# SSD layer: convolution taps read PSUM, weight high halves move to ScalarE, four row buffers, first weight splits ahead of the layer barrier

## The diff under test

Five things change.

1. `tile_in` becomes one ScalarE instruction from PSUM to `s_xc` (640 columns, tap 1 with bias). VectorE's three other taps read the projected tile in PSUM, each in two instructions (512 and 128 columns, the ends cut short where the tap reaches over). TensorE takes a bank pair again only when the last tap is done (`s_conved`). `s_raw` is gone.
2. In the groups, the high half of a weight unit is a ScalarE copy (`high`), and GpSimd does the low half only (`low`), after it.
3. Four row buffers instead of three. GpSimd masks chunks 0 to 3 ahead of the group, VectorE only chunk 4. The rows of chunk 3 are loaded with the first three.
4. Order: ScalarE's SiLU of the fourth tile moves behind `turned(1)` of the next group; on TensorE `outer(0)` and `outer(1)` come ahead of `inner(2)`, `inner(3)` moves from q = 4 to the end of q = 3, `inner(4)` from q = 5 to q = 4; on VectorE `weights(3)` comes ahead of `outer(2)`.
5. At the start of layers 1, 2 and 3 GpSimd splits what fits in the ring (two slabs, or three units) before it enters the barrier. In layer 0 the barrier stays first.

```diff
             def tile_in(n, count, g, conv):
                 act.wait_ge(S["s_pj_done"], count + 1)
-                if n > 2:
-                    act.wait_ge(S["s_conved"], 4 * g + conv - 1)
-                raw = s_raw[:, conv % 2]
-                act.activation(raw[:, RAW_LAT:RAW_LAT + LAT], src(n)[:, 0:LAT], ACT.Copy)
-                act.activation(raw[:, RAW_CTX:RAW_CTX + CTX], src(n)[:, LAT:TOK], ACT.Copy).then_inc(S["s_pj_read"], 1)
-                act.wait_ge(S["s_pj_read"], count + 1)
-                act.activation(s_xc[:, conv], raw[:, 0:CONV], ACT.Identity,
-                               bias=pcol(col("ssd_conv_b") + conv_tile(conv, g)),
-                               scale=pcol(col("ssd_conv_w") + conv_tile(conv, g))).then_inc(S["s_tap0"], 1)
+                act.activation(s_xc[:, conv], src(n), ACT.Identity, bias=pcol(col("ssd_conv_b") + conv_tile(conv, g)),
+                               scale=pcol(col("ssd_conv_w", 32) + conv_tile(conv, g))).then_inc(S["s_tap0"], 1)
+            def high():
+                u, _, full, _ = slabs.take(TILE)
+                act.wait_ge(w_loaded[u // 2][u % 2], full[0])
+                act.activation(unit(w_hi, u), unit(ring, u), ACT.Copy).then_inc(S["s_w_high"], 1)
...
-                for tt in range(LC):
-                    turned(tt)
+                turned(0)
+                turned(1)
+                silu(g, 3)
+                turned(2)
+                turned(3)
...
                 gate(1)
-                for tt in range(3):
-                    exps(tt)
+                if last < 2:
+                    high()
+                exps(0)
+                exps(1)
+                if last < 2:
+                    high()
+                exps(2)
...
-            def taps(n, g):
+            def taps(n, g, at):
+                src = wide(big(at % 2))
                 dve.wait_ge(S["s_tap0"], 4 * g + n + 1)
-                for k in range(1, CW):
-                    ins = dve.scalar_tensor_tensor(out=s_xc[:, n], in0=s_raw[:, n % 2, k:k + CONV],
+                for k in (0, 2, 3):
+                    off = k - 1
+                    for s in range(2):
+                        c = seg(s)
+                        out_at = slice(max(c.start, c.start - off), min(c.stop, c.stop - off))
+                        ins = dve.scalar_tensor_tensor(out=s_xc[:, n, out_at], in0=src[:, out_at.start + off:out_at.stop + off],
...
                 outer(0)
                 outer(1)
-                ssd_mask(dve, dve_t, g, 3)
-                ssd_mask(dve, dve_t, g, 4)
+                weights(3)
                 outer(2)
                 outer(3)
-                weights(3)
+                ssd_mask(dve, dve_t, g, LC)
                 if last < 2:
-                    taps(1, g + 1)
-                weights(4)
+                    taps(1, g + 1, IN + 3)
+                weights(LC)
...
-                        steps((1, [(inner, 2)]), (2, [(outer, 0)]), (3, [(outer, 1)]), (5, [(outer, 2)]), (7, [(outer, 3)])),
-                        steps((3, [(inner, 3)])),
-                        steps((1, [(inner, 4)]))]
+                        steps((1, [(outer, 0)]), (2, [(outer, 1)]), (3, [(inner, 2)]), (5, [(outer, 2)]), (6, [(outer, 3)]),
+                              (7, [(inner, 3)])),
+                        steps((6, [(inner, 4)])),
+                        steps()]
                 for q, between in enumerate(plan):
-                    n = IN + PER * g + q
                     if q < (2 if last == 2 else PER):
-                        pe.wait_ge(S["s_pj_read"], n - 1)
+                        if q in (2, 3):
+                            pe.wait_ge(S["s_pj_read"], 2 * g + q)
+                        else:
+                            pe.wait_ge(S["s_conved"], 4 * g + (3, 4, 0, 0, 5, 6)[q])
...
+                def low(q):
+                    u, _, _, _ = slabs.take(TILE)
+                    pool.wait_ge(S["s_w_high"], PER * g + q + 1)
+                    pool.tensor_tensor(unit(w_lo, u), unit(ring, u), unit(w_hi, u).bitcast(F32), ALU.subtract
+                                       ).then_inc(w_split, 1)
...
                 if last < 2:
-                    split_tile(pool)
+                    low(4)
                     if last < 1:
-                        split_tile(pool)
-                    for tt in range(3):
+                        low(5)
+                    for tt in range(LC):
                         ssd_mask(pool, pool_t, g + 1, tt)
...
-                fence(pool, "pool")
+                if l == 0:
+                    fence(pool, "pool")
+                    mla_splits(pool, 0, 2)
+                elif l % 3 == 0:
+                    mla_splits(pool, 0, 2)
+                    fence(pool, "pool")
+                elif l % 3 == 1:
+                    ssd_first_splits(pool)
+                    fence(pool, "pool")
+                else:
+                    split_slab(pool, n=16)
+                    split_slab(pool)
+                    fence(pool, "pool")
```

More of the change, by code:

```diff
@@ L946, in mla_in_dve, with mla_splits @@
                 dve.tensor_tensor(lo, x, hi.bitcast(F32), ALU.subtract).then_inc(y_split, 1)
-        def mla_splits(pool):
-            for s in range(MLA_IN):
+        def mla_splits(pool, first, end):
+            for s in range(first, end):
                 split_slab(pool, (7, 7) if s == KEY_SLAB else HALVES)
@@ L1514, in silu @@
                 act.activation(s_xc[:, conv], s_xc[:, conv], ACT.Silu).then_inc(S["s_x_ready"], 1)
-            act.wait_ge(zeroed, 2)
+            for s in range(MLA_IN):
+                slabs.take((7, 7) if s == KEY_SLAB else HALVES)
+            for _ in range(PAIRS):
+                slabs.take(PAIR_DMAS)
+            for _ in range(D_MODEL // (SLAB // KD)):
+                slabs.take(HALVES)
+            slabs.take(TILES2)
+            slabs.take((0,))
+            for _ in range(7):
+                slabs.take(TILE)
             act.wait_ge(small_loaded, 64)
@@ L1577, in body @@
                 for c in range(2):
-                    for s, part in ((0, slice(0, LAT)), (1, slice(C_CTX, CONV))):
-                        ins = act.activation(y_tile(g, c)[:, seg(s)], s_xc[:, c, part], ACT.Copy, scale=s_dcol[:, bass.ds(2 * g + c, 1)])
-                    ins.then_inc(S["s_dx_done"], 1)
+                    act.activation(y_tile(g, c), s_xc[:, c], ACT.Copy, scale=s_dcol[:, bass.ds(2 * g + c, 1)]
+                                   ).then_inc(S["s_dx_done"], 1)
                 gate(1)
-                for tt in range(3):
-                    exps(tt)
+                if last < 2:
+                    high()
+                exps(0)
+                exps(1)
+                if last < 2:
+                    high()
+                exps(2)
                 act.wait_ge(S["s_fin_done"], g + 1)
@@ L1596, in body @@
                     tile_in(IN + 4, at + 4, g + 1, 2)
+                    high()
                     silu(g + 1, 2)
                     tile_in(IN + 5, at + 5, g + 1, 3)
+                    if last < 1:
+                        high()
                 for c in range(2):
@@ L1762, in ssd_pool @@
                                ).then_inc(small_loaded, 16)
[L1763 removed]
             pool.memset(s_acc, 0.0).then_inc(zeroed, 1)
[L1765 to L1767 removed]
+            for _ in range(5):
                 split_tile(pool)
[L1769 to L1770 removed]
+            pool.wait_ge(zeroed, 1)
+            for tt in range(LC):
                 ssd_mask(pool, pool_t, 0, tt)
             def body(g, u, last):
+                def low(q):
[3 more added lines that the diff above has]
+                                       ).then_inc(w_split, 1)
                 def add(n):
@@ L1784, in body @@
                 if last < 2:
-                    for _ in range(3):
-                        split_tile(pool)
+                    for q in range(3):
+                        low(q)
                 add(0)
@@ L1789, in body @@
                 if last < 2:
-                    split_tile(pool)
+                    low(3)
                 add(2)
@@ L2362, in ml_pool @@
             split_slab(pool)
-            split_slab(pool)
             with pool.Fori(0, ML_HEADS) as h:
```

93 lines of the change are left out of this document (45 added, 48 removed).

## The computation

```python
z, xbc, dt = jnp.split(h @ w_in, [SSD_INNER, SSD_INNER + SSD_CONV_DIM], axis=-1)
xbc = jax.nn.silu(centred_dwconv(xbc, conv_w, conv_b))      # 4 taps: -1, 0, +1, +2; each sequence alone
...
lmat = jnp.exp(jnp.where(tri, seg, -jnp.inf))               # per head, 128 x 128 in a chunk
mm = cb[..., None] * lmat * dt
y = einsum(mm, xg) + einsum(cc, hg) * exp(acs)              # inside a chunk, and from the carried state
...
y = rmsnorm((y_f + flip(y_b) + d_skip * xs) * silu(z), norm_g) @ w_out
```

## Baseline

| what | value |
|---|---|
| median of three runs | 3089.72 us (3083.28 to 3095.95) |
| the profiled execution: its own time | 3089.62 us |
| its span in the profile | 3088.1 us |
| TensorE matmuls busy | 2656.2 us, 86% of the span |
| VectorE busy | 1333.6 us, 43% |
| ScalarE busy | 930.6 us, 30% |
| GpSimd busy | 1387.8 us, 45% |
| SSD layer in the span | from about 602 us (end of layer 0's output product) to about 1402 us |

### Its profile

One profiled execution on the slowest core, in us unless ns is written; L12 is line 12 of the kernel. 1 busy time (PEld: TensorE's weight loads), 2 busy tenths in 40 slices (PEclk: granted clock), 3 DMA queues, 4 the chain that ended last, 5 costly groups with the idle time before them and its releaser, 6 DMA issues.

```text
span 3088.1 us, 43112 instructions
## 1 busy us (share of the span) xinstructions
PE 2656.2 (86%) x15831; PEld 2194.0 (71%) x15831; DVE 1333.6 (43%) x1764; ACT 930.6 (30%) x1797; POOL 1387.8 (45%) x863
## 2 busy tenths in 40 slices
PE   5998897878888888596899899899899597988878
PEld 3975665767777787595884884784794496966657
DVE  4244444278777787512313412412412304255552
ACT  3233433134444444302321221221221202344421
POOL 2523323456666664450531741740641463534442
PEclk8999999889999999696899999999999898999989
DMA  5254353343333332321121221221220322211011
GB/s 212 69 164 125 106 152 129 83 83 96 100 100 96 96 96 76 92 86 45 42 77 41 70 77 41 69 77 31 74 83 14 102 85 69 58 27 22 26 48 61
DMA packets 315654, 247.02 MB, mean 80 GB/s; under 512 B 63454, under 2 KB 291344, under 8 KB 313972
## 3 DMA queue, kind: packets, MB, share of 16 engines
q1 hardware_dynamic: 309040, 211.69, 24.0%
q10 hardware_dynamic: 2404, 21.22, 1.7%
q0 software_dynamic: 4064, 12.05, 1.6%
HBM read 220.69 MB, written 24.22 MB: 79 GB/s over the span
## 4 chain that ended last, share of the span: by engine, by line
PE 68%; DVE 15%; issue 7%; ACT 5%; POOL 3%; DMA 1%; POOLq 1%; SPq 0%; DVEq 0%; ACTq 0%
PE ps L247 14%; PE ps L248 13%; PE ps L249 13%; PE ps L2118 4%; PE ps L1021 3%; DVE room L1628 3%; PE ps L1052 2%; PE ps L2129 2%; PE ps L2062 2%; PE ps L1035 2%; PE ps L2078 2%; DVE xT L564 2%; PE ps L1000 1%; POOL w_hi L269 1%; DVE room_r L664 1%
## 5 line engine op out<-in xcount | busy, mean ns | idle before, releaser
L247 PE MATMUL ps<-h_hi,w_hi 128*128 128x320 f32 x1744 | 581.3, 333 | 96.4 <-DVE h_lo L571 59.3
L249 PE MATMUL ps<-h_hi,w_lo 128*128 128x320 f32 x1744 | 553.3, 317 | 5.4 <-issue 5.4
L248 PE MATMUL ps<-h_lo,w_hi 128*128 128x320 f32 x1744 | 554.1, 318 | 0.0
L247 PE MATMUL ps<-room_r,w_hi 128*128 128x320 f32 (+1 forms) x1280 | 416.3, 325 | 65.3 <-DVE room_r L664 37.0
L269 POOL TENSOR_TENSOR w_hi<-ring,ones 128x1024 fp32r<-128x1024 f32 (+1 forms) x142 | 280.8, 1978 | 407.6 <-DMA ring<-in_mla_w_in_dram 87.2
L247 PEld LDWEIGHTS ps<-h_hi,w_hi 128*128 128x128 f32 x1744 | 342.7, 196 | 117.0 <-issue 88.7
L248 PE MATMUL ps<-room_r,w_hi 128*128 128x320 f32 (+1 forms) x1280 | 409.1, 320 | 0.0
L249 PE MATMUL ps<-room_r,w_lo 128*128 128x320 f32 (+1 forms) x1280 | 408.9, 319 | 0.0
L270 POOL TENSOR_TENSOR w_lo<-ring,w_hi 128x1024 fp32r<-128x1024 f32 (+1 forms) x142 | 351.1, 2473 | 11.1
L248 PEld LDWEIGHTS ps<-h_lo,w_hi 128*128 128x128 f32 x1744 | 343.1, 197 | 0.6
L249 PEld LDWEIGHTS ps<-h_hi,w_lo 128*128 128x128 f32 x1744 | 341.6, 196 | 0.0
(11 more groups left out here) (340 smaller groups left out, 4679.5 us busy)
## 6 DMA issues: line engine op xcount, KB each, us to landing
ring<-in_ssd_w_in_dram SPq DMA_DIRECT2D x48, 512.0 KB, 4.1
ring<-in_ml_w_in_dram SPq DMA_DIRECT2D x48, 512.0 KB, 4.6
room<-acs_rows SPq DMA_DIRECT2D x80, 256.0 KB, 5.4
ring<-in_mla_w_in_dram SPq DMA_DIRECT2D x24, 512.0 KB, 4.8
hT<-in_ada_w_dram SPq DMA_DIRECT2D x8, 1536.0 KB, 7.0
yT<-in_ada_w_dram SPq DMA_DIRECT2D x8, 1536.0 KB, 11.2
x_rows<-xT ACTq DMA_DIRECT2D x8, 1280.0 KB, 8.1
xT<-x_rows ACTq DMA_DIRECT2D x4, 2560.0 KB, 9.1
```

The costliest lines, as they stand in the source:

```text
L247: pe.matmul(dst, a_hi, b_hi, start=start, stop=False)
L248: pe.matmul(dst, a_hi, b_lo, start=False, stop=False)
L249: return pe.matmul(dst, a_lo, b_hi, start=False, stop=stop)
```

## On the chip

Change in run time: -3.6%.

| | before | after |
|---|---|---|
| median of the runs, us | 3086.65 (4 runs, 3083.28 to 3095.95) | 2977.89 (4 runs, 2976.36 to 2978.19) |
| ratio, 95% interval | | 0.9642 (0.9619 to 0.9665) |
| span of the profiled execution, us | 3088.1 | 2976.1 |
| mean granted clock | 0.925 | 0.941 |

The change gives 109 us, or 3.6%. Forecast were 84, a time of 3005; the range, 2962 to 3056, holds the result.

A forecast was written before the change was run, and what follows sets the result against it. TensorE and its waits were taken to bound the groups, VectorE the layer starts. Kinds A and C 88, first group 3.5, last group 4, layer starts 12.8, less 12 + 12: 3089.6 - 84.3 gives 3005 us, range 2962 to 3056.

The forecast's parts named there:

- Taps from PSUM: VectorE's twelve taps per group fall from 18.4 to 13.1 us; no gain in waits was credited.
- four new waits: TensorE waiting for VectorE's last tap before reusing a bank pair; costed at 0, covered by the next tile.
- kind A: TensorE's wait at the turn for the first transpose's copy, behind the fourth tile's SiLU on ScalarE: 33.0 + 1.4 us.
- SiLU moved: Putting two turn copies ahead of the fourth tile's SiLU on ScalarE removes all of kind A, 34.4 us.
- Fourth buffer, mask 3 on GpSimd: Two masks leave VectorE, so Kind C goes, 24.3 us; the fourth inner product's successor was costed at 0.
- Kind C: TensorE's seven waits at the fourth inner product, behind VectorE's masks: about 24.3 us, one of them 3.47 us.
- High halves on ScalarE, and GpSimd's new timetable: Charges in the groups: first inner product waits 1.0 us longer each, second waits 1 us each, 12 us apiece.
- rival 3: Waits move: Kind C returns at the fifth inner product and the second waits 2 us, time 3053; chance 0.20.
- rival 2: Products ahead of kind B lose their GpSimd stretch, no new waits appear, kind B goes: 2951 us; chance 0.15.
- kind B: TensorE's eight waits at the first inner product, after VectorE products made while GpSimd split a unit: 19.7 us.
- Layer starts and first group: Splits ahead of the barrier in layers 1 to 3 gain 12.8 us; the first group's vanished wait gains 3.5.
- Clock: Each microsecond TensorE waits costs 0.5 us more, so a removed wait returns one and a half times its length.

## Looking back

### Why the prediction was right, and where it was not

The direction came as forecast, and five of six pieces of the span came within 4 us of it; the groups did not. By its own steps:

- **Taps from PSUM.** Their durations and the cover of the four new waits were right. The term of 0 was not: alone the taps give 31 us. The prediction counted the 5.3 us a group that VectorE gets back, but gave them to no wait; they shorten the wait of the SiLU, which is kind A itself. In the change this part wasn't undone: beside four row buffers there is no room in SBUF for the padded ones.
- **SiLU moved.** Kind A went, with about 52 us of time counted for it. The cause given was at best one of several: undoing the order costs 11. The order alone on the kernel before was not tried. Kind A shrinks in the old order too, by the taps or by the high halves alone: 29.1 us of it before, 6.2 with the taps, 19.6 with the high halves moved.
- **Fourth buffer, mask 3 on GpSimd.** Sized at 24.3 x 1.5 = 36; undoing the mask costs 25. Kind C is all but gone as well with the high halves moved alone, so it was not this part's to claim in full. A wait of 1.2 us came at the fifth inner product, a small part of rival 3. The fourth buffer and the new order on TensorE and VectorE were not undone by themselves; their share is not known.
- **High halves on ScalarE, and GpSimd's new timetable.** This is the step that failed. It was charged 12 + 12 us against the change, and what VectorE gets back was put at nothing; it brings 41 alone and 56 within it. What was missed is the first half of rival 2: VectorE's SBUF work ahead of waits loses its stretch, and kind B falls from 2.0 to 2.4 us to 1.1 to 1.4, though it doesn't go. The rows for it were at hand, and the prediction gave that rival 0.15. Of the two charges, the first was right in kind: the copy ahead of the exponentials makes the first inner product wait 0.7 to 0.9 us longer, and moving it takes 7.5 us off the seven periods, 9.8 with the loop written out, though 2 off the medians of the looped kernel. The second was too high: 0.57 us in four of seven groups, not 1 in each.
- **Layer starts and first group.** Sized at 12.8, with the norm at 15.5 us in layers 1 and 3 as forecast; 18.5 measured by undoing them, 16 alone. The barrier delay was shorter than taken, layer 3 gave 7.3 for 5.5, and layer 2's share is open. Layer 1's beginning gave 10.7 for 10.4, but that doesn't show the first group's 3.5: it is 95.0 us before, 86.5 with the splits alone, 86.5 with all else but the splits, and 84.3 with both.
- **Clock.** Taken at 0.5 us for each microsecond waited. In the groups it gave back 5.5 / 7.4 = 0.74. The short waits that are left cost none: between 960 and 1095 us, with seven waits of 0.6 to 1.4 us, the clock is 1.00.

Undone one at a time, the order, the mask, the high halves and the splits cost 11 + 25 + 56 + 18.5 = 110.5 us, as much as the whole gain of 109, and the taps aren't among them. The parts share waits, so this sum is no account of the gain. The taps, high halves and splits alone on the kernel before give 31 + 41 + 16 = 88, with the order and the mask not tried there.

Held against these undoings (and the taps against their run alone), the terms were too low by 31 us for the taps, some 80 for the high halves and 6 for the splits, and too high by 41 for the order and 11 for the mask. They offset one another in part, and the time that they made missed by 27 us. That it came so near is partly luck: single terms missed by more than the whole.

### What to carry to other kernels

Where GpSimd and VectorE both work from SBUF, moving a GpSimd pass to ScalarE is worth what VectorE gets back, not what GpSimd loses; look at the durations of VectorE's instructions ahead of TensorE's waits, beside a GpSimd one and without. When a wait is fed by a chain, as tap, SiLU, copy, each part that shortens the chain removes the same wait, so price them together and credit it once. When a new releaser turns up for a wait, look at which count the waiting instruction needs and when that came: here the loop's jump took the name of a tap in several kernels. When the waits of a loop are down to a microsecond or so, its jumps are the largest ones left, and writing it out is the next step.

### What the runs showed of the hardware

- With GpSimd memsets, 77 us in 460, VectorE's carry took 951 ns (967 without them), and a product beside them 0.69 us; as much time in GpSimd operations with two SBUF inputs raised the carry to 1461 ns and the kernel by 60 us. A product beside a low half took up to 2.89 us.
- VectorE's taps with one operand in PSUM kept 747 to 749 ns on 511 columns, whether GpSimd was busy for 247 or 315 of 460 us.
- A jump back of the group loop costs TensorE 5.5 and 6.5 us of waiting in the change (5.8 and 7.5 before), and writing the loop out saves 17 us for two.
- TensorE's granted clock stayed at its upper level (1.00, 2.4 GHz) through 135 us with seven waits of 0.6 to 1.4 us; over the whole 460 us, which hold the two jumps of 5.5 and 6.5 us and the 4.1 us wait, it was 0.98.
